# A hybrid decoder step: first block by parts, query sums ahead of the memory projection, both key turns together

**Profiler page.** The page is one execution under the profiler, slowest core; times in us unless marked ns, Lnnn a source line. Parts: engine busy times, 40 slices in busy tenths (PEclk is TensorE's granted clock), DMA queues, the critical chain, the costliest instruction groups (busy, mean ns, idle before and its releaser), DMA issues. The chain is left out here.

```text
span 1898.3 us, 32139 instructions
## 1 busy us (share of the span) xinstructions
PE 1805.0 (95%) x13759; PEld 1518.6 (80%) x13759; DVE 810.2 (43%) x1523; ACT 602.6 (32%) x1184; POOL 465.8 (25%) x366
## 2 busy tenths in 40 slices
PE   6998999999999889999899999999899999999998
PEld 5954555679997456666688999999799999999986
DVE  4255666731101444445405555555551115651433
ACT  5221434431113423233113343443432223222311
POOL 4110000012221155543029200000034454445200
PEclk8998999999999999999999999999999999999999
DMA  6532000301113457744116423221043335433322
GB/s 204 154 114 79 1 12 12 117 23 45 45 45 115 139 195 245 267 136 126 40 52 168 126 50 75 57 69 47 18 137 95 90 84 161 109 84 87 109 77 89
DMA packets 198377, 184.92 MB, mean 97 GB/s; under 512 B 51325, under 2 KB 164541, under 8 KB 198109
## 3 DMA queue, kind: packets, MB, share of 16 engines
q1 hardware_dynamic: 174988, 129.41, 23.1%
q0 software_dynamic: 20592, 52.63, 9.2%
q10 hardware_dynamic: 2656, 0.84, 0.2%
HBM read 160.57 MB, written 29.56 MB: 100 GB/s over the span
## 5 line engine op out<-in xcount | busy, mean ns | idle before, releaser
L292 DVE TENSOR_SCALAR sb<-sb 128x1536 int32<-128x1536 int32 (+3 forms) x135 | 94.9, 708 | 347.6 <-DMA sb<-in_w_branch 150.4
L2899 POOL TENSOR_TENSOR weights_low<-sb 128x1536 fp32r<-128x1536 f32 x42 | 148.0, 3525 | 175.2 <-DVE sb L292 175.2
L3022 PE MATMUL ps<-h_high_again,weights_high 128*128 128x272 f32 x688 | 142.5, 288 | 2.0 <-ACT weights_high L2938 2.0
L3022 PE MATMUL ps<-h_high_again,weights_low 128*128 128x272 f32 x688 | 142.5, 288 | 0.0
L3022 PE MATMUL ps<-h_low,weights_high 128*128 128x272 f32 x688 | 142.5, 288 | 0.0
L1132 POOL TENSOR_TENSOR gate_weights_low<-sb 128x1024 fp32r<-128x1024 f32 x14 | 37.2, 2659 | 390.3 <-DVE sb L292 390.3
L3022 PEld LDWEIGHTS ps<-h_high_again,weights_high 128*128 128x128 f32 x688 | 108.3, 188 | 2.2 <-ACT weights_high L2938 2.2
L3022 PEld LDWEIGHTS ps<-h_high_again,weights_low 128*128 128x128 f32 x688 | 108.4, 188 | 0.0
L3022 PEld LDWEIGHTS ps<-h_low,weights_high 128*128 128x128 f32 x688 | 108.4, 188 | 0.0
L2366 PE MATMUL ps<-h_high_again,recurrence_weights_high 128*128 128x384 f32 (+1 forms) x432 | 104.5, 350 | 2.1 <-ACT sb L2182 1.2
L2938 ACT CAST weights_high<-sb 128x1536 fp32r<-128x1536 f32 (+1 forms) x44 | 64.3, 1460 | 105.6 <-POOL weights_low L2899 102.2
(11 more groups left out here) (368 smaller groups left out, 4062.9 us busy)
## 6 DMA issues: line engine op xcount, KB each, us to landing
sb<-in_w_in SPq DMA_DIRECT2D x82, 512.0 KB, 4.2
sb<-in_w_branch SPq DMA_DIRECT2D x48, 256.0 KB, 4.6
sb<-in_x_prompt SPq DMA_DIRECT2D x16, 512.0 KB, 4.4
values_by_level<-values POOLq DMA_DIRECT2D x56, 128.0 KB, 4.0
sb<-values_by_level POOLq DMA_DIRECT2D x7, 896.0 KB, 7.8
out<-sb SPq DMA_DIRECT2D x10, 512.0 KB, 2.8
h_high<-h_high_in_dram SPq DMA_DIRECT2D x8, 544.0 KB, 7.7
h_high_again<-h_high_in_dram SPq DMA_DIRECT2D x8, 544.0 KB, 11.2
```

Of the source, the lines that this page charges most:

```text
L292: return nc.vector.tensor_scalar(high.bitcast(I32), x.bitcast(I32), -4096, None, ALU.bitwise_and)
L2899: nc.gpsimd.tensor_tensor(flat(wLowR[slot]), flat(wLow[slot]), flat(wHigh[slot]), ALU.subtract)\
L3022: mm = nc.tensor.matmul(bank(4 * (k % 2) + s, n=HS2), w[:, c, :], x[:, t0:t0 + HS2], start=c == 0 and part == 0, stop=c == DC - 1 and part ...
```

**Old kernel.**

| | before |
|---|---|
| median of 3 runs | 1900.7 us |
| profiled execution | 1900.07 us |
| its span in the trace | 1898.3 us |
| TensorE matmul busy | 1805.0 us (95%) |
| VectorE busy | 810.2 us (43%) |
| ScalarE busy | 602.6 us (32%) |
| GpSimd busy | 465.8 us (25%) |

**Computes.**

```python
h = rmsnorm(x, g_norm)
z = h @ w_in                       # split: cq 384, ckv_raw 256, kr 32, gates, ...
q = einsum('btr,rhe->bthe', rmsnorm(cq, g_q), w_uq)      # 8 heads, 64 plain + 32 rotary
ckv = rmsnorm(ckv_raw, g_kv)
k_pe = rope(kr, pos)
# prompt: k_nope = ckv @ w_uk, causal softmax attention over the 1024 tokens
# sample: q_lat = q_nope @ w_uk^T, attention over a paged cache of latents
mem_k, mem_v = split(rmsnorm(mem, g_mem) @ w_mem_kv)     # 256 memory tokens, third branch
```

**Change tried.** Units 0 and 1 of the first block are now computed part by part, both units in turn, each part with a wait of its own: the first part waits for the rounded tiles and weights, the second for the low tiles, the third for the low weights. The turns of tiles 3 and 4 come behind both units. VectorE evacuates tile 2 ahead of the first low weights. Query sums and rotary swap stand ahead of the first half of the memory projection, and ScalarE's root for the queries ahead of the memory's evacuation. In prompt attention the second head's key weights are turned right behind the first head's, into a buffer of their own.

```diff
@@ ScalarE, first block
+                root(0)
                 for n in range(2):
                     memory(n)
-                root(0)
@@ VectorE, first block
                 evacuate(1)
+                evacuate(2)
                 weights_low(0)
-                evacuate(2)
@@ TensorE, first block
-                def project(u):
+                def project(u, part):
                     s, n = u // len(CHUNKS), u % len(CHUNKS)
                     _, _, _, piece, high, low = CHUNKS[n]
                     t0, tn = TOKEN_SPANS[s]
-                    if n == 0:
+                    w, x = ((high, hFirst), (high, hLow), (low, hFirst))[part]
+                    if part == 0 and n == 0:
+                        pe.wait_ge(s_hh, 3 * s + 3)
+                    if part == 1 and n == 0:
                         pe.wait_ge(s_hl, 3 * s + 3)
-                    if s == 0:
+                    if part == 0 and s == 0:
+                        pe.wait_ge(s_wh, piece + 1)
+                    if part == 2 and s == 0:
                         pe.wait_ge(s_wd, piece + 1)
-                    if u >= 6:
+                    if part == 0 and u >= 6:
                         pe.wait_ge(s_c_ev, u - 5)
-                    for part, (w, x) in enumerate(((high, hFirst), (high, hLow), (low, hFirst))):
-                        for c in range(DC):
-                            mm = nc.tensor.matmul(bank(u % 6, n=tn), w[:, c, :], x[:, c, t0:t0 + tn],
-                                                  start=part == 0 and c == 0, stop=part == 2 and c == DC - 1)
-                    mm.then_inc(s_c, 1)
+                    for c in range(DC):
+                        mm = nc.tensor.matmul(bank(u % 6, n=tn), w[:, c, :], x[:, c, t0:t0 + tn],
+                                              start=part == 0 and c == 0, stop=part == 2 and c == DC - 1)
+                    if part == 2:
+                        mm.then_inc(s_c, 1)
...
-                for u in range(PROJECTIONS):
-                    project(u)
+                for part in range(3):
+                    project(0, part)
+                    project(1, part)
+                turn(AHEAD1)
+                turn(AHEAD1 + 1)
+                for u in range(2, PROJECTIONS):
+                    for part in range(3):
+                        project(u, part)
                     if AHEAD1 + u < 11:
                         turn(AHEAD1 + u)
...
                 pe.wait_ge(s_ev, 22)
-                memory(0)
                 pe.wait_ge(s_c_ev, PROJECTIONS)
                 feature_sums(0, 2)
...
                 mm.then_inc(s_rmm, 1)
+                memory(0)
                 memory(1)
@@ prompt attention
-        wkT_h = work.take(2, 128)
+        wkT_h = [work.take(2, 128)]
...
+        wkT_h += [work.take(2, 128)]
...
-                      + [("turn", 0, 0), ("keys", 0, 0), ("latent", 0, 0), ("keys", 0, 1), ("turn", 1, 0), ("latent", 1, 0)])
+                      + [("turn", 0, 0), ("turn", 1, 0), ("keys", 0, 0), ("latent", 0, 0), ("keys", 0, 1), ("latent", 1, 0)])
...
-        WEIGHTS_USED = TURNED[1] + 1
+        WEIGHTS_USED = max(TURNED[1], LAST_KEYS) + 1
```

More of the change, by code:

```diff
@@ L868, in unit @@
                         return
-                    kind, _, x = PAIR_UNITS[v]
+                    kind, head, x = PAIR_UNITS[v]
                     b = UNIT_BANK[v % 3]
@@ L880, in unit @@
                     if kind == "turn":
-                        nc.vector.tensor_copy(wkT_h[0:NOPE].rearrange("p c k -> p (c k)"), bank(b, NOPE, n=256))\
+                        nc.vector.tensor_copy(wkT_h[head][0:NOPE].rearrange("p c k -> p (c k)"), bank(b, NOPE, n=256))\
                             .then_inc(s_uv, 1)
@@ L995, in unit @@
                         for c in range(2):
-                            mm = nc.tensor.matmul(bank(b, at=TN * c, n=TN), wkT_h[0:NOPE, c, :],
+                            mm = nc.tensor.matmul(bank(b, at=TN * c, n=TN), wkT_h[hh][0:NOPE, c, :],
                                                   qT3[n % 4][0:NOPE, TP:T], start=True, stop=True,
```

**After the run.** Change in run time: -0.74%.

The changed kernel takes 1887.9 us (median of six runs, 1881.81 to 1890.37) against 1900.68 us before (1899.9 to 1902.02). The ratio is 0.9926, with a 95% interval of 0.9914 to 0.9937: 14.1 us less by the ratio (0.0074 x 1900.68), 12.0 to 16.3 by its interval. The profiled execution took 1883.46 us, its span is 1881.6 us; it is one of the two short runs of the six, so the difference of the two spans, 16.7 us, is more than the change is worth. Of the 16.7 us, 13.7 lie ahead of a matmul that starts at 931.44 us before and 917.74 after; nearly all of the rest, 3.0 us, lies between it and one at 1352.25 and 1335.57, where the change touches nothing.

A forecast was written before the change was run, and what follows sets the result against it. TensorE, busy 95% of the span, was taken to bound the kernel. Terms 1.4 + 5.0 + 1.3 + 1.8 + 2.0 = 11.5 us, less 0.5 given back, led to 1889.7 us, range 1886.5 to 1894.5.

The forecast's parts named there:

- The wait of the latents' turns: Latents' turns before the next block: TensorE's 4.24 us wait and the slow turns behind it go, next block 5.0 us earlier.
- The first units: First block's start: first unit starts near 20.5 instead of 23.90, turn 4 waits about 2 us; 1.4 us kept.
- Pair 0 of prompt attention: 36 projections started at full clock lose about 1.3 us; the last latent's 1.76 us wait, priced at 1.8, goes.
- The three other pairs: Prompt attention behind pair 0: the last latent's 0.76 us wait behind the second key turn goes in each; 2.0 us.
- The feared hold-up by the key copies: Risk on the other side: key copies of 1.39 us, now earlier in VectorE's steps, hold up score maxima in three pairs.
- Given back: Later stages wait on TensorE, so little of the gain should be given back; 0.5 us taken off.

**Why the prediction was right.**

The forecast was 1889.7 us, with 1886.5 to 1894.5 as its range. The measured median is 1887.9 us, and 1886.6 by the ratio, just inside. The forecast's sum of 11.0 us is too small, below the interval of 12.0 to 16.3. The waits that it named did go; that the time fell in the range is in part luck, as single terms missed on both sides (pair 0 by 1.2 us too much, the others by 0.5 to 1.6 too little). The main cause is the one to which the forecast gave the most: idle time of TensorE behind the feature sums. Before, TensorE stood 4.24 us in the latents' turns, because VectorE came late to copy them. With the sums and the rotary key ahead of the memory projection the wait is gone (the fifth turn at 144.40 us has no idle time before it), and the next block starts 5.6 us earlier relative to unit 2. That step alone made the kernel 5.9 us faster (interval 3.4 to 8.2), out of 14.1.

**The wait of the latents' turns: 5.0 us forecast, 5.6 measured, with half of the reason missing.** The forecast blamed the reciprocal of the query root, 6.95 us on VectorE. That it ended too late is right: cut to 272 of its 1088 columns in the old order it took 1.85 us, and the wait was gone. But the forecast did not see why it began so late. In the timeline of the kernel before, the instructions ahead of it were slow:

```profile
131.72 1.28 DVE L566 TENSOR_TENSOR sb<-sb 32x1088 f32<-32x1088 f32 x1
132.03 6.53 POOL L374 TENSOR_TENSOR first_gate_low<-sb,first_gate_high 128x1024 fp32r<-128x1024 f32 x2 [72.42 <-ACT first_gate_high L469]
133.04 3.32 DVE L567 TENSOR_TENSOR sb<-sb 32x1088 f32<-32x1088 f32 x1
136.39 2.26 DVE L568 COPY sb<-sb 128x128 f32<-128x128 f32 x1
```

Two instructions of the same shape stand at 131.72 and 133.04; the first took 1.28 us, the second, begun while GpSimd was at its pass over the low parts of the first gate weights, 3.32. The copy behind it took 2.26 us, and 0.23 in the changed kernel, where GpSimd was idle. The two lost 2.04 + 2.03 = 4.07 us, and the wait was 4.24. With GpSimd's pass moved to 114.64 us and the order on TensorE as before, the wait fell to 0.18 us and the kernel was 5.9 us faster (3.8 to 8.0), as much as by the new order on TensorE. So the wait could be taken away at three places: the order, the reciprocal's length, or the moment of GpSimd's pass. The change moved the rotary key ahead of that pass. The pass now meets the three products that normalise the query, which take 6.30 us instead of 3.88, and there VectorE has 4.82 us to spare.

The Trainium skill's page "SBUF — State Buffer", section "Who interferes with whom", says that a VectorE instruction with two SBUF inputs contends with a GpSimd instruction that reads SBUF, that a copy in a two-port mode contends with GpSimd, and that an instruction with at most one SBUF input outside such a mode does not. The trace agrees on the first, 3.32 us for 1.28, and on the last: the reciprocal took 6.95 us with GpSimd beside it (129.47 to 131.25 in the kernel after) and without. The copy's 2.26 us for 0.23 fits the second, but no row shows which mode it ran in.

**The first units: 1.4 us forecast, 3.0 measured, of which 1.8 are the waits.** The forecast had a start near 20.5 us, slow first matmuls as before, and a wait of about 2 us for turn 4. The start came at 19.84, as tile 2 was evacuated at 17.42 (before 19.07), and the wait was 1.87. With the 0.42 us of the earlier token load taken off, 4.06 - 0.42 - 1.87 = 1.8 us are the change's. The term that differs most is the pace: the first 16 matmuls took 5.28 us before (23.90 to 29.18) and 4.31 after (19.84 to 24.15), 0.97 less. That the new order brought this is not shown: with GpSimd's pass moved alone and the old order here they took 4.24 us. With the first units alone in parts, unit 2 started 2.53 us earlier, and the time, 1897.52 us, has an interval that holds no gain.

**Pair 0 of prompt attention: 1.3 + 1.8 us forecast, 1.9 measured.** The first step that was mis-sized is that the block starts at full clock once the wait is gone. Its projections up to the first key turn went from 13.65 to 12.74 us, 0.9 less and not 1.3, and the block still started at a low granted clock (0.65 from 148 to 152 us in the profiled run). Nor is it shown that the missing wait brought the 0.9. With the wait still there these projections took 13.65, 12.55 (first units alone) and 13.64 us (key turns alone); without it 12.74, 12.74 (query sums alone), 14.05 (GpSimd's pass alone) and 11.82 (short reciprocal, granted clock 1.00).

From the first key turn to the value projection it is 7.13 to 6.13 us, 1.0 less and not 1.8, and the same 6.13 with the key turns alone. The step that failed is a bank. Units take three PSUM banks in turn, and each waits for the unit three places before. With both turns first, the first key unit moves from the bank of the second plain-query unit to that of the third, which ScalarE evacuates only after it has ended: a new wait of 0.53 us, which the trace of the key turns alone has too. The other 0.2 us lie in the units themselves; the two key units take 1.91 us each to the next start, before 1.81 and 1.83.

**The three other pairs: 2.0 us forecast, 3.1 measured.** The 0.76 us wait ahead of the last latent is gone in each, as forecast; three of them are 2.3 us, which the forecast counted as 2.0. The wait of 0.54 us for the next pair's first scores fell to 0.32 as well, which had not been counted. One pair takes 53.70 us before and 52.68 after, in the full change and with the key turns alone. The feared hold-up by the key copies did not show: no pair became longer.

**Given back: 0.5 us forecast, none found.** The stretches give 13.6 us and the ratio 14.1, and from the matmul at 931.44 us (917.74 after) back to the start of the span it is 13.7.

**What to carry to other kernels.**

When TensorE waits on a late instruction of another engine, look ahead of that instruction for neighbours that took longer than the same shape elsewhere: here two short VectorE instructions beside a GpSimd pass made nearly the whole wait, and moving the pass was worth as much as a new order on TensorE. When units share banks in rotation, a reorder changes which evacuation each unit waits for, so write down the pair of unit and predecessor for the new order before pricing it. Parts whose times scatter more than they are worth can be sized from the starts of TensorE's rows, stretch by stretch, but only in stretches that repeat where nothing was changed: here pair 0's scores to pair 1's repeated to 0.02 us, while the start of unit 2 moved by 1.4 us with no change ahead of it.

**What the runs showed of the hardware.**

Matmuls can start slowly while the record of the granted clock shows full speed. Busy time in two windows, of the kernel before and then of the kernel with the sums moved (length, busy us of each engine with its instructions, granted clock, DMA share, GB/s):

```profile
24.00:28.00 4.00, 4.00 (x13) 4.00 (x14) 3.68 (x3) 3.53 (x4) 0.00 (x0) 0.50 0.77 282
```

```profile
24.00:28.00 4.00, 4.00 (x14) 4.00 (x14) 3.68 (x3) 3.25 (x4) 0.00 (x0) 1.00 0.87 322
```

The records say 1.2 and 2.4 GHz, but TensorE did 13 and 14 matmuls, and the first eight took 2.93 us in both. In the kernel after, whose first unit had started at 19.84 us, 24 fell into the same window. So the pace is better read from the starts than from the record. The Trainium skill's page "TensorE: Matmul & The Clock Gate", Part 1, section "Seeing it yourself", warns that the trace's events of the clock gate have been seen to be unreliable; these two windows agree.

The clock also falls at places that change from run to run. The first four score matmuls of pair 2 took 3.27 us in the kernel before (at 301.91 us, granted clock 0.68 from 301 to 305) and 1.96 in the kernel after (at 289.36, granted clock 1.00 from 289 to 291). That is not the order: with the sums moved alone they took 3.44, with the short reciprocal alone 1.96.

Single executions also differ in code that no edit touches. From the matmul at 931.44 us to the one at 1352.25, the kernel before took 420.8 us and the kernel with the sums moved 420.9, those with the key turns and with the short reciprocal 419.7, and the kernel after, that with the first units and that with GpSimd's pass 417.8 or 417.9. The stretch behind it took 24.2 us in four of the seven traces and 27.2 to 28.2 in three. Such differences are larger than most parts of this change. The six runs of the kernel after, with mean granted clocks of 0.990 to 0.995, spread over 8.6 us, and the 29 runs of the kernel before, with 0.982 to 0.990, over 7.5. What sets them off stays open.
